# Attention probabilities and values of the hybrid mixers split into upper and lower parts

**Profile.** The page is one execution under the profiler, slowest core; times in us unless marked ns, Lnnn a source line. Parts: engine busy times, 40 slices in busy tenths (PEclk is TensorE's granted clock), DMA queues, the critical chain, the costliest instruction groups (busy, mean ns, idle before and its releaser), DMA issues.

```text
span 3467.5 us, 51118 instructions
## 1 busy us (share of the span) xinstructions
PE 3438.4 (99%) x19728; PEld 2906.9 (84%) x19728; DVE 2446.7 (71%) x4223; ACT 1515.5 (44%) x2603; POOL 187.7 (5%) x266
## 2 busy tenths in 40 slices
PE   9999999999999999999999999999999999999999
PEld 7777777888876788888999888899989998878998
DVE  5777775777766577777667767766686667677666
ACT  5555554322343332234444444444454444444444
POOL 0000000000000000000110000010001100000100
PEclk9999999999999999999999999999999999999999
DMA  4222223667421267744655322465446543225654
GB/s 148 80 73 77 80 65 104 223 220 227 129 72 55 73 223 219 226 156 116 152 143 144 86 73 79 128 150 145 126 133 152 147 122 89 68 69 154 152 145 108
DMA packets 207827, 444.89 MB, mean 128 GB/s; under 512 B 28976, under 2 KB 78512, under 8 KB 207600
## 3 DMA queue, kind: packets, MB, share of 16 engines
q1 hardware_dynamic: 171952, 325.55, 30.5%
q0 software_dynamic: 35648, 116.28, 14.2%
HBM read 438.73 MB, written 2.10 MB: 127 GB/s over the span
## 4 chain that ended last, share of the span: by engine, by line
PE 94%; DVE 3%; issue 1%; ACT 1%; DMA 0%; SPq 0%; DVEq 0%; ACTq 0%
PE psP L1423 18%; PE psP L1428 18%; PE psP L1424 18%; PE psS L1572 7%; PE psS L1573 7%; PE psS L1571 7%; PE psP L1653 3%; PE psP L1660 3%; PE psP L1654 3%; PE psS L1996 1%; PE psS L1716 1%; PE psM L2019 1%; PE psS L1880 1%; PE psS L1685 1%; PE psS L1698 0%
## 5 line engine op out<-in xcount | busy, mean ns | idle before, releaser
L1423 PE MATMUL psP<-a_hi,w_hi 128*128 128x512 f32 x1736 | 686.7, 396 | 1.2 <-ACT a_hi L1376 1.2
L1428 PE MATMUL psP<-a_lo,w_hi 128*128 128x512 f32 x1736 | 677.6, 392 | 0.0
L1424 PE MATMUL psP<-a_hi,w_lo 128*128 128x512 f32 x1736 | 676.8, 390 | 0.0
L819 ACT ACTIVATE w_hi<-raw 128x1024 fp32r<-128x1024 f32 (+3 forms) x411 | 341.4, 831 | 398.5 <-PE psP L1428 398.5
L2112 DVE TENSOR_TENSOR w_lo<-raw,w_hi 128x1024 fp32r<-128x1024 f32 (+3 forms) x411 | 386.7, 941 | 164.0 <-ACT w_hi L819 160.7
L1423 PE MATMUL psP<-h_hi,w_hi 128*128 128x512 f32 x1024 | 407.2, 398 | 4.1 <-ACT h_hi L911 2.3
L1424 PE MATMUL psP<-h_hi,w_lo 128*128 128x512 f32 x1024 | 399.4, 390 | 0.0
L1423 PEld LDWEIGHTS psP<-a_hi,w_hi 128*128 128x128 f32 x1736 | 326.8, 188 | 79.2 <-issue 15.8
L1428 PE MATMUL psP<-h_lo,w_hi 128*128 128x512 f32 x1024 | 391.8, 391 | 0.0
L2503 DVE TENSOR_TENSOR s_lo<-s_raw,s_hi 128x1024 fp32r<-128x1024 f32 (+1 forms) x288 | 314.5, 1092 | 104.8 <-ACT s_hi L982 104.7
L1428 PEld LDWEIGHTS psP<-a_lo,w_hi 128*128 128x128 f32 x1736 | 325.7, 188 | 71.2 <-DVE a_lo L3169 0.9
(11 more groups left out here) (412 smaller groups left out, 6146.8 us busy)
## 6 DMA issues: line engine op xcount, KB each, us to landing
s_raw<-in_gu SPq DMA_DIRECT2D x360, 256.0 KB, 3.5
adaw<-in_ada POOLq DMA_DIRECT2D x96, 768.0 KB, 5.4
raw<-in_gu SPq DMA_DIRECT2D x120, 512.0 KB, 3.7
s_raw<-in_gu POOLq DMA_DIRECT2D x144, 256.0 KB, 4.1
raw<-in_down SPq DMA_DIRECT2D x128, 256.0 KB, 2.9
raw<-in_qkv SPq DMA_DIRECT2D x40, 512.0 KB, 3.5
raw<-in_mix_in SPq DMA_DIRECT2D x34, 512.0 KB, 3.5
raw<-in_qkv SPq DMA_DIRECT2D x64, 256.0 KB, 3.0
```

The source lines that it names most:

```text
L819: nc.scalar.activation(w_hi[:, s, 0:cols], raw[:, s, 0:cols], copy).then_inc(hi_done, 1)
L1423: nc.tensor.matmul(psP[:, s, :], hi, rhs[0](kt), start=(n == 0), stop=False)
L1424: nc.tensor.matmul(psP[:, s, :], lo, rhs[0](kt), start=False, stop=False)
L1428: mm = nc.tensor.matmul(psP[:, s, :], w_hi[:, s, kt * P:kt * P + P], rhs[1](kt), start=False, stop=(n == K - 1))
```

**Timings so far.**

| | before |
|---|---|
| median of 3 runs | 3470.63 us |
| span of the profiled execution | 3467.5 us |
| PE busy (matmuls) | 3438.4 us, 99% |
| DVE busy | 2446.7 us, 71% |
| ACT busy | 1515.5 us, 44% |
| share of PE in the chain that ended last | 94% |
| share of `psM L2019` (probabilities times values) in that chain | 1% |
| granted TensorE clock in the 40 slices | 9 tenths or more in all |

**Reference program.**

```python
SEQ, N_HEADS, V_HEAD_DIM, Q_BLOCK, DEPTH = 512, 8, 64, 128, 2

def causal_attention(q, k, v):        # q, k (1, 512, 8, 96), v (1, 512, 8, 64)
    outs = []
    for i in range(S // Q_BLOCK):     # 4 blocks of 128 queries
        kv_len = (i + 1) * Q_BLOCK    # block i reads keys 0 .. 128 (i + 1)
        qi = q[:, i * Q_BLOCK:kv_len]
        s = jnp.einsum('bqhd,bkhd->bhqk', qi, k[:, :kv_len]).astype(jnp.float32) * scale
        p = jax.nn.softmax(jnp.where(mask, s, -jnp.inf), axis=-1)
        outs.append(jnp.einsum('bhqk,bkhd->bqhd', p.astype(v.dtype), v[:, :kv_len]))
    return jnp.concatenate(outs, axis=1)

def hybrid_mixer(h, ...):
    c_q, c_kv, k_pe, gate_b, gate_c, val = split(h @ w_in)
    q = rms_norm_2(c_q) @ w_uq        # and rope on its last 32 columns
    k_nope, v = split(rms_norm_2(c_kv) @ w_ukv)
    attn = causal_attention(q_full, k_full, v)
    conv = gate_b * causal_short_conv(gate_c * val, conv_w)
    return concatenate([rms_norm_2(attn), rms_norm_2(conv)]) @ w_o
```

**Modification.** The values come out of PSUM in two parts: ScalarE writes the upper part `v_hi2`, and VectorE the lower part `v_lo2` (into a part of `a_hi` that is not in use then). The turned probabilities come out in the same way: ScalarE writes `probT2_hi`, VectorE then subtracts it from the same PSUM bank into `probT2_lo`. These two have one buffer each, where `probT2` had two. The one float32 matmul for each block of 128 keys is replaced with three float32r matmuls of the same shape, and `weigh` and `turn` wait for the lower part.

```diff
-        v_all = blk2("v_all", [P, 4, T])
+        v_hi2 = blk2("v_hi2", [P, 4, T], F32R)
-        probT2 = blk2("probT2", [P, 2, T])
+        probT2_hi = blk2("probT2_hi", [P, T], F32R)
+        probT2_lo = blk2("probT2_lo", [P, T], F32R)
+        v_lo2 = a_hi[:, HK:KT, :]
...
# ScalarE
-                    nc.scalar.activation(v_all[:, b, :], psP[:, pos.slot(), :], copy, scale=small[:, 1, 2, b:b + 1]).then_inc(evac_done, 1)
+                    nc.scalar.activation(v_hi2[:, b, :], psP[:, pos.slot(), :], copy, scale=small[:, 1, 2, b:b + 1])\
+                        .then_inc(v2_high.sem, 1)
...
-                    nc.scalar.activation(probT2[:, n % 2, 0:cols], psS[:, 0, T:T + cols], copy).then_inc(probT2_ready, 1)
+                    nc.scalar.activation(probT2_hi[:, 0:cols], psS[:, 0, T:T + cols], copy).then_inc(probT2_ready, 1)
...
# TensorE
                 def turn(n):
-                        pe.wait_ge(probT2_ready, l * 32 + n)
+                        pe.wait_ge(*probT2_low.at(l * 32 + n))
...
                 def weigh(n):
-                    pe.wait_ge(probT2_ready, l * 32 + n + 1)
+                    pe.wait_ge(*probT2_low.at(l * 32 + n + 1))
...
                     for j in range(i + 1):
-                        mm = nc.tensor.matmul(psM[:, i * 64:(i + 1) * 64], probT2[:, n % 2, j * P:(j + 1) * P],
-                                              v_all[:, j, h * 64:(h + 1) * 64], start=(j == 0), stop=(j == i))
+                        keys, cols, dst = slice(j * P, (j + 1) * P), slice(h * 64, (h + 1) * 64), psM[:, i * 64:(i + 1) * 64]
+                        nc.tensor.matmul(dst, probT2_hi[:, keys], v_hi2[:, j, cols], start=(j == 0), stop=False)
+                        nc.tensor.matmul(dst, probT2_hi[:, keys], v_lo2[:, j, cols], start=False, stop=False)
+                        mm = nc.tensor.matmul(dst, probT2_lo[:, keys], v_hi2[:, j, cols], start=False, stop=(j == i))
                     mm.then_inc(pv2_done, 1)
...
# VectorE
+                def value_low(b):
+                    dve.wait_ge(*v2_high.at(4 * l + b + 1))
+                    v.scalar_tensor_tensor(v_lo2[:, b, :], psP[:, pos.slot(), :], small[:, 1, 2, b:b + 1],
+                                           v_hi2[:, b, :].bitcast(F32), ALU.mult, ALU.subtract).then_inc(evac_done, 1)
+                    pos.step()
+
+                def prob_low(n):
+                    dve.wait_ge(probT2_ready, l * 32 + n + 1)
+                    cols = (n % 4 + 1) * P
+                    v.tensor_tensor(probT2_lo[:, 0:cols], psS[:, 0, T:T + cols], probT2_hi[:, 0:cols].bitcast(F32), ALU.subtract)\
+                        .then_inc(probT2_low.sem, 1)
...
                 for b in range(4):
-                    pos.step()
+                    value_low(b)
...
                 masked(2)
+                prob_low(0)
                 prep(K_STEP + 6)
                 finish([("q", 1)])
                 for n in range(32):
...
                     if n + 3 < 32:
                         masked(n + 3)
+                    if n + 1 < 32:
+                        prob_low(n + 1)
```

More of the change, by code:

```diff
@@ L566, in program @@
         ffn_rooted, r_silu = Later(hvar_ready, TOKEN_TILES - 8), Later(exp1_done, TOKEN_TILES - 8)
+        v2_high, probT2_low = Later(ket_done, 8), Later(kq_ready, 8)
         s_landed = {name: Later(x_in[k] if k < 4 else consts_in, 32) for k, name in enumerate(("a11", "s1", "s3", "a12", "a22"))}
```

**Outcome.** The kernel now needs 0.8% more time.

The kernel after takes 3497.68 us (3496.93 to 3498.44), against 3470.5 us before: 27.2 us more, a ratio of 1.008 with a 95% interval of 1.0066 to 1.0095. It is slower.

A forecast was written before the change was run, and what follows sets the result against it. The prediction took TensorE to bound the kernel where the change acts. It added 17.6 us for its extra products and 3 us for waits to the time before, 3470.5 us, predicting 3491 us, range 3473 to 3503 us.

The forecast's parts named there:

- 17.6 us for TensorE's own work: TensorE's probabilities-by-values matmuls: three products for two add 0.11 us per block of keys, 160 blocks, so 17.6 us.
- 3 us for waits: VectorE's added subtractions, in order and 71% busy, must fit into 3.6 us between weighings; some wait, 3 us added.
- A narrow product costs 0.11 us whatever it holds: TensorE's probabilities-by-values matmul: a narrow float32r product costs the same 0.11 us as a float32 record, for its weight load.
- The strongest way to the other side: On TensorE, successive float32r loads take half, 0.055 us per matmul: 8.8 us saved, about 3462 us; chance of faster 0.08.
- no wait to be removed: TensorE waited for turned probabilities once in 125 us, for 0.2 us, so its added work reaches the end almost whole.

**Why the prediction was right on the direction and short on the waits.**

The kernel became slower by 27.2 us (3470.5 to 3497.68) for two reasons of about the same size. TensorE runs three narrow products (128 x 128 by 128 x 64) where each float32 matmul ran two records of that shape: alone this cost 15.0 us. And TensorE now waits for VectorE to make the lower parts: alone this cost 15.4 us. Each of the two figures has a 95% interval of some 6 us to either side. The forecast was 3491 us, 20.4 us more than before, made up of 17.6 us for TensorE's own work and 3 us for waits. The second term was a quarter of what the waits cost; that the time still fell into the stated range, 3473 to 3503 us, owes more to the width of the range than to the sum.

**A narrow product costs 0.11 us whatever it holds: right.** The prediction took 0.11 us from the float32 records and gave it to the float32r ones because their weight loads last as long. Twelve float32r products took 1.25 us from the first start to the scores. With two such products for each block of keys the kernel took 3469.29 us, as long as before (3469.25 us). With 128 columns in place of 64 it took 3498.03 us, as long as with 64, and the products were still 0.11 us apart. The columns therefore do not set the price, and neither does the type; the load of a 128 x 128 stationary operand is what all of them share. Where the stationary operand is half as large, 128 x 64, records of the same 64 columns come 0.029 us apart in the kernel before, 0.058 us on either half of the output. The Trainium skill ("TensorE: Matmul & The Clock Gate", section on LDWEIGHTS) says that a load goes by the number of columns of the stationary operand, at 1.2 of them per ns, which makes an estimate of 107 ns for 128; the 0.11 us between starts agrees, and so do the 0.058 us for 64 columns. One row of the kernel before does not: transposes with a stationary operand of 64 x 128 (L1674, 31.4 to 32.2 us) also come 0.058 us apart. So that the size of the stationary operand counts is shown; that its columns alone do is not.

**The strongest way to the other side, float32r loads at half the price: wrong.** It would have shown in the kernel with two products of the upper parts as well, which was not faster (0.9999, interval 0.9990 to 1.0009).

**17.6 us for 160 products more: right as TensorE's own work, some 3 us too much for the span.** Up to the turning behind the scores, one head's four weighings took 1.11 us longer, which makes 17.8 us for 16 heads. Yet with three products and no work for VectorE the kernel took 3484.29 us, 15.0 us over before. The prediction said that there was no wait to be removed, from a row that spoke of the probabilities only. Before the change TensorE also waited for VectorE's query (0.6 us in the first mixer) and for the normalised output (0.7 us); with TensorE later, these became 0.2 and 0.5 us, and the 0.2 us for the probabilities went. That is 1.6 us in both mixers; the other 1.2 us lie within the interval of the measurement. Work added to an engine that waits elsewhere is partly paid by those waits.

**3 us for the waits: the step that failed.** Measured, VectorE's part cost 15.4 us with two products, and 12.2 us (27.2 less 15.0) on top of the third. The prediction set the 3.6 us between two weighings against the steps that must fit into it, took VectorE's mean busy share of 71%, and added 3 us that no row gave. But VectorE works in order, and the subtraction stands behind other work, at some steps behind more than 3.6 us of it. Timelines of the kernel after around the second weighing, of ScalarE, VectorE and TensorE:

```profile
1999.52 0.39 ACT L1361 ACTIVATE probT_hi<-psS 128x256 fp32r<-128x256 f32 x1 [0.37 <-PE psS L2012]
...
1997.66 1.22 DVE L3017 TENSOR_TENSOR w_lo<-raw,w_hi 128x1024 fp32r<-128x1024 f32 x1
1998.91 0.68 DVE L3051 TENSOR_TENSOR pe<-ybuf,rope 32x512 f32<-32x512 f32 x1
1999.63 0.69 DVE L3052 TENSOR_TENSOR prod<-ybuf,rope 32x512 f32<-32x512 f32 x1
2000.34 0.42 DVE L3053 COPY q<-ybuf 64x512 f32<-64x512 f32 x1
2000.80 0.68 DVE L3055 TENSOR_TENSOR q<-pe,prod 32x512 f32<-32x512 f32 x1
2001.54 0.06 DVE L2144 MEMSET spare<- 128x1 f32 x1
2001.62 0.75 DVE L3099 CUSTOM_DVE_ANT_0 prob<-psS,mask,qscale 128x512 f32<-128x512 f32 x1
...
2002.29 0.42 DVE L3146 TENSOR_TENSOR probT_lo<-psS,probT_hi 128x256 fp32r<-128x256 f32 x1
...
2001.19 0.39 PE L1433 MATMUL psP<-cq_lo,w_hi 128*128 128x512 f32 x1
2002.77 0.30 PE L2025 MATMUL psM<-v_hi,probT_hi 128*128 128x64 f32 x1 [1.18 <-DVE probT_lo L3146]
```

ScalarE had the upper part ready at 1999.91 us. VectorE came to the subtraction at 2002.29 us, after a weight tile, a whole query and the mask of a later step (4.6 us from 1997.66 us on, with no pause between them), and TensorE stood for 1.18 us. At the first weighing and at the one at 2102 us it was the same: the subtraction started 2.3 and 2.2 us after its input was ready. Before the change the turned probabilities needed ScalarE alone. The Trainium skill ("TensorE: Matmul & The Clock Gate", section on the architectural detail of the array) calls VectorE's queue strictly first in, first out; the rows agree: the subtraction started 2.4 us after its input was ready, and all that time VectorE was busy with what stands ahead of it.

That these waits are nearly the whole of VectorE's part can be read from the starts. The kernel with three products and no work for VectorE runs the same 19888 matmuls. Its first two weighings start 3.53 us apart, those of the kernel after 4.97 us (1997.80 and 2002.77):

```profile
1994.62 0.19 PE L2025 MATMUL psM<-v_hi,probT_hi 128*128 128x64 f32 x1
...
1998.15 0.19 PE L2025 MATMUL psM<-v_hi,probT_hi 128*128 128x64 f32 x1
```

Taken so, start by start, TensorE of the kernel after falls 6.6 us further behind in each mixer: 1.6 us at the values, 2.6 at the first two weighings, 1.9 at three weighings from 2102 us on, 0.9 at the normalised outputs, less 0.4 for a query that it no longer waits for. Twice that is 13.2 us, where the two kernels differ by 13.4 us (3484.29 and 3497.68 us); in the profiled executions, which differ by 15.4 us, the rest lies outside the mixers. The idle times of the view are shorter, since they count from the end of the record before.

With the subtraction cut to one column the same waits stayed (2.3 us in the first mixer in place of 3.1) and the kernel still took 3493.09 us, 23.7 us over before, so of the 12.2 us some 8.7 stayed (the wait for the values, which this kernel leaves as it was, among them): it is mostly the place and partly the length. Leaving out the values' subtractions instead gave 3494.48 us, 25.1 us over before; it removed TensorE's wait for them (1.4 us in the first mixer), and left the two waits at the first weighings as they were. So these waits do not come from a backlog that the values leave. That an order of VectorE's work with the subtraction earlier would remove them was not tried.

**What to carry to other kernels.**

A matmul of few columns was priced by its stationary operand here: count weight loads, not columns. Splitting a float32 matmul of 64 columns into three products made three loads of two. When a step is given to a helper engine that works in order, look at what stands ahead of it there, at the step where that is longest, and not at the mean busy share or the mean time between two steps. And when work is added to an engine that waits now and then for others, expect some of the price back from those waits.

**What the hardware showed beyond that.**

Up to 128 columns came free: products of 128 x 128 by 128 x 128 in float32r followed one another in the same 0.11 us as those with 64 columns, and the whole kernel took 3498.03 against 3497.68 us. A float32 matmul of 64 columns and two float32r ones of the same shape cost the same, 3469.25 and 3469.29 us for the kernel, so the price did not see the type of the operands.
